# One block of instructions for the second network's odd layer, with its last attention units among the output projection

## The edit

The odd layer's second half moves into the block of its first half, so one list of tiles runs from the even layer's output projection to the end. The last quad's units are placed from the middle of that quad's last product to the first pair of tiles of `mix1`, which run together through the eight steps; the splits of `o` are issued at fixed unit steps (`MixSplit`), and tiles 6 and 7 are split straight from their bank. In the latent attention a unit is transposed three steps behind its scores (two before), with a ring of four tiles of probabilities; the wait for plain queries is one tile at a time; `qr` comes ahead of `kn` from quad 1 on; the rotation is done in quarters of 128 columns. Splits of weights into freed slots come half a tile later, in the latent attention and in the first network's attentions from `chk_q` on.

```diff
-                together = j.together if isinstance(j, TokenJob) else 1
+                together = j.together if isinstance(j, TokenJob) else 2 if (j, u) == (pair, 0) else 1
...
-            few = few or s.job is few_banks
+            few = (few or s.job is few_banks) and not (s.job is pair and s.u == 2)
...
+    def freed_at_once(self, n):
+        return [] if n in self.late else self.freed_by(n)
+
+    def freed_late(self, n):
+
+        return self.freed_by(n - 1) if n - 1 in self.late else []
+
...
-                        hook.scalar(e, n, n + 1)
+                        hook.scalar(e, n, n + 0.5)
+                    for part in self.freed_late(n):
+                        self.split_high(e, part)
+                    for hook in hooks:
...
-                for part in self.freed_by(s.n):
+                for part in self.freed_at_once(s.n):
...
-    SCALE, TURN, VALUES, OUT = 1, 2, 3, 4
-
-    def __init__(self, core, bank, places, queries, keys, values, out, bias, ready, before=None, apart=False):
+    SCALE = 1
+
+    def __init__(self, core, bank, places, queries, keys, values, out, bias, ready, before=None, apart=False, turn=2,
+                 split=None):
         self.core, self.UNITS = core, len(places)
         self.PAIRS = self.UNITS // 8
+        self.TURN, self.VALUES, self.OUT, self.RING = turn, turn + 1, turn + 2, turn + 1
         last, step = places[-1], places[-1] - places[-2]
         self.places = list(places) + [last + step * (n + 1) for n in range(self.OUT + 1)]
         self.queries, self.keys, self.values, self.out, self.bias, self.ready = queries, keys, values, out, bias, ready
-        self.before, self.apart = before, apart
+        self.before, self.apart, self.split = before, apart, split
         self.score, self.turned, self.o_bank = bank[0:2], bank[2:4], bank[4:6]
         self.probs, self.probs_T, self.neg_max, self.sums, self.inverse = core.pair_attention_space
...
-            last = e.transpose(self.turned[n % 2][:, kt * P:(kt + 1) * P], self.probs[:, n % 3, kt * P:(kt + 1) * P],
+            last = e.transpose(self.turned[n % 2][:, kt * P:(kt + 1) * P], self.probs[:, n % self.RING, kt * P:(kt + 1) * P],
...
-                e.wait_ge(*self.multiplied.at(4 * (r + 1)))
-                e.tensor_copy(self.out(r), self.o_bank[r % 2][:, :]).then_inc(self.kept.sem, 1)
+                if self.split and r in self.split.DIRECT:
+                    self.split.low_of_bank(e, r, self.o_bank[r % 2])
+                else:
+                    e.wait_ge(*self.multiplied.at(4 * (r + 1)))
+                    e.tensor_copy(self.out(r), self.o_bank[r % 2][:, :]).then_inc(self.kept.sem, 1)
+            if self.split:
...
-                if m >= 3:
-                    e.wait_ge(*self.turned_p.at(m - 2))
-                e.activation(self.probs[:, m % 3, 0:keys], self.score[m % 2][:, 0:keys], ACT.Exp,
+                if m >= self.RING:
+                    e.wait_ge(*self.turned_p.at(m - self.RING + 1))
+                e.activation(self.probs[:, m % self.RING, 0:keys], self.score[m % 2][:, 0:keys], ACT.Exp,
                              bias=self.neg_max[:, m % 4:m % 4 + 1],
                              accum_out=self.sums[:, m % 4:m % 4 + 1]).then_inc(self.exped.sem, 1)
+            if self.split:
+                r = self.pair_ending(m, self.OUT)
+                if r in self.split.DIRECT:
+                    e.wait_ge(*self.multiplied.at(4 * (r + 1)))
+                    self.split.high_of_bank(e, r, self.o_bank[r % 2])
+                self.split.scalar_step(e, m)
...
-        probs, probs_T = (core.alias(name, [P, 3, T], F32, at + n * 3 * T * 4) for n, name in enumerate(("probs", "probs_T")))
+        probs, probs_T = core.alias("probs", [P, 4, T], F32, at), core.alias("probs_T", [P, 3, T], F32, at + 4 * T * 4)
...
+class MixSplit:
+
+
+    DIRECT = (6, 7)
+
+    def __init__(self, core, src, high, low, steps, free):
+        self.src, self.high, self.low, self.steps, self.free = src, high, low, steps, free
+        self.hi, self.lo = Span(core.sig("split_hi"), KD), Span(core.sig("split_lo"), KD)
+
+    def scalar_step(self, e, m):
+        for k, step in enumerate(self.steps):
+            if m == step:
+                if k == 0:
+                    e.wait_ge(*self.free)
+                e.wait_ge(*self.attention.kept.at(k + 1))
+                e.activation(self.high(k), self.src(k), ACT.Copy).then_inc(self.hi.sem, 1)
+
+    def vector_step(self, e, m):
+        for k, step in enumerate(self.steps):
+            if m == step:
+                e.wait_ge(*self.hi.at(k + 1))
+                e.tensor_tensor(self.low(k), self.src(k), self.high(k).bitcast(F32), ALU.subtract).then_inc(self.lo.sem, 1)
+
+    def high_of_bank(self, e, r, bank):
+        e.activation(self.high(r), bank[:, :], ACT.Copy).then_inc(self.hi.sem, 1)
+
+    def low_of_bank(self, e, r, bank):
+        e.wait_ge(*self.hi.at(r + 1))
+        e.tensor_tensor(self.low(r), bank[:, :], self.high(r).bitcast(F32), ALU.subtract).then_inc(self.lo.sem, 1)
+
+    def ready(self, e, s, k):
+        if s.u == 0:
+            e.wait_ge(*self.lo.at(k + 1))
 
 
...
-        e.tensor_tensor(swapped, swapped, self.sine[:, :], ALU.mult).then_inc(turned.sem, 1)
-        e.tensor_tensor(x, x, self.cosine[:, :], ALU.mult).then_inc(turned.sem, 1)
-        e.wait_ge(*turned.at(2))
-        e.tensor_tensor(x, x, swapped, ALU.add).then_inc(turned.sem, 1)
+        quarters = [slice(t * P, (t + 1) * P) for t in range(NT)]
+        for q in quarters:
+            e.tensor_tensor(swapped[:, q], swapped[:, q], self.sine[:, q], ALU.mult).then_inc(turned.sem, 1)
+            e.tensor_tensor(x[:, q], x[:, q], self.cosine[:, q], ALU.mult).then_inc(turned.sem, 1)
+        e.wait_ge(*turned.at(2 * NT))
+        for q in quarters:
+            e.tensor_tensor(x[:, q], x[:, q], swapped[:, q], ALU.add).then_inc(turned.sem, 1)
 
...
+                if quad:
+                    add(f"qr{quad}", 1, 6, heads(q_b, 6, quad, HD, ROPE))
                 add(f"kn{quad}", 2, 2, heads(kv_b, 2, 2 * quad, 0, HD, 2), group=2)
-                add(f"qr{quad}", 1, 6, heads(q_b, 6, quad, HD, ROPE))
+                if quad == 0:
+                    add(f"qr{quad}", 1, 6, heads(q_b, 6, quad, HD, ROPE))
...
+    g.late = range(first, len(g.subs) - 1)
...
-    names += [f"{s}{quad}" for quad in range(4) for s in (("v",) if quad < 2 else ()) + ("kn", "qr", "qn")]
-    g = Gemm(core, ctx, [J[name] for name in names], norms=("up00", "kv"), few_banks=J["v1"], bank=bank, given=8,
-             few_first=J["mix0a"])
+    names += ["v0", "kn0", "qr0", "qn0", "v1", "qr1", "kn1", "qn1", "qr2", "kn2", "qn2", "qr3", "kn3", "qn3"]
+    split = MixSplit(core, tile_of(o), tile_of(core.AH), tile_of(core.AL), SPLIT_STEPS, core.weights.used.at(J["qn3"].parts[-1].g + 1))
+    J["mix1"].bind(act, split.ready, Residual(core, DN_ALPHA, x_placed))
+    g = Gemm(core, ctx, [J[name] for name in names + odd.names], norms=("up00", "kv", "up10"), few_banks=J["v1"], bank=bank, given=8,
+             few_first=J["mix0a"], pair=J["mix1"])
     states.g = g
     ffn.norms(g, "kv")
...
+        if n % 8 == 0:
+            e.wait_ge(*g.act_of(g.last_sub(J[f"qn{n // 16}"], n // 8 % 2)))
         if n % 16 == 0:
-            e.wait_ge(*g.act_of(g.last_sub(J[f"qn{n // 16}"], 1)))
...
-    for quad in range(1, 4):
-        first = g.start_of(J[f"kn{quad}"])
-        span = [(first + n, t) for n, t in enumerate((1.4, 1.4, 4.1, 4.1, 4.1))]
-        places += places_over(span, 16, 1.4)
-    places += [len(g.subs) + n / 16 for n in range(16)]
+    for quad in range(4):
+        span = [(g.last_sub(J[f"qn{quad}"], 1).n, 4.1)] if quad else []
+        if quad < 3:
+            rotary, keys, plain = (g.start_of(J[f"{s}{quad + 1}"]) for s in ("qr", "kn", "qn"))
+            span += [(rotary, 4.1), (keys, 1.4), (keys + 1, 1.4), (plain, 4.1)]
+            places += places_over(span, 16, 2.0)
+        else:
+            places += [span[0][0] + place for place in LAST_PLACES]
     mla = PairAttention(core, bank[2:8], places, of_quad(qs), of_quad(ks),
-                        lambda kt, head: v[:, kt, HD * head:HD * head + HD], tile_of(o), causal, ready)
-    g.run(states, RopeLoad(rope, states.dve.of("lo3")), ffn.first_norm, ffn.second_norm, kv_norm, RopeFirst(rope), q_norm, rope, mla)
+                        lambda kt, head: v[:, kt, HD * head:HD * head + HD], tile_of(o), causal, ready, turn=3, split=split)
+    split.attention = mla
+    g.late = range(g.start_of(J["v1"]), g.start_of(J["mix1"]))
+    g.run(states, RopeLoad(rope, states.dve.of("lo3")), ffn.first_norm, ffn.second_norm, kv_norm, RopeFirst(rope), q_norm, rope, mla,
+          odd.first_norm, end)
     core.stage_no += 1
+
+
+SPLIT_STEPS = (51, 52, 53, 54, 55, 57)
+LAST_PLACES = [0.5, 0.7, 0.9] + [1.03 + 0.11 * n for n in range(13)]
...
-def odd_out(core, ctx, A, o, out):
-    norm_space(core, ctx)
```

(79 more changed lines are left out.)

## What the kernel has to compute

```python
def odd_mixer(x, positions, w_in, q_norm_g, w_q_b, kv_norm_g, w_kv_b, w_out):
    ...
    q = (rms_norm_2(cq, q_norm_g) @ w_q_b).reshape(B, S, MLA_HEADS, MLA_NOPE + MLA_ROPE)
    kv = (rms_norm_2(ckv, kv_norm_g) @ w_kv_b).reshape(B, S, MLA_HEADS, MLA_NOPE + MLA_V)
    ...
    q_pe = apply_rope(q_pe, cos[:, :, None, :], sin[:, :, None, :])
    k_pe = apply_rope(k_pe, cos, sin)
    o = block_causal_mla_attention(q_nope, q_pe, k_nope, k_pe, v)
    return o.reshape(B, S, MLA_MIX) @ w_out
...
        x = layer_norm(DN_ALPHA * x + h, ln_g[i, 0], ln_b[i, 0])
        x = layer_norm(DN_ALPHA * x + swiglu_ffn(x, ffn_w_gate_up[i], ffn_w_down[i]), ln_g[i, 1], ln_b[i, 1])
```

## Where the time went without the edit

| what | us |
|---|---|
| median of 3 runs (2286.65 to 2289.3) | 2288.2 |
| the profiled execution's own time | 2284.7 |
| its span in the profile | 2283.0 |
| PE busy | 2195.1 (96%) |
| DVE busy | 1035.8 (45%) |
| ACT busy | 842.6 (37%) |
| POOL busy | 240.9 (11%) |

### Its profile

The page is one execution under the profiler, slowest core; times in us unless marked ns, Lnnn a source line. Parts: engine busy times, 40 slices in busy tenths (PEclk is TensorE's granted clock), DMA queues, the critical chain, the costliest instruction groups (busy, mean ns, idle before and its releaser), DMA issues. The chain is left out here.

```text
span 2283.0 us, 34897 instructions
## 1 busy us (share of the span) xinstructions
PE 2195.1 (96%) x14575; PEld 1797.0 (79%) x14575; DVE 1035.8 (45%) x1706; ACT 842.6 (37%) x1480; POOL 240.9 (11%) x300
## 2 busy tenths in 40 slices
PE   8999999999999999979989999999999989999998
PEld 7777668888888887767768888888876669888887
DVE  5343336353444345556456443334545465333335
ACT  5444444342233245234334322222455544222231
POOL 4000000000000011112325000001422104000000
PEclk9999999999999999989999999999999999999999
DMA  5312123233333223200013333333342022333321
GB/s 168 92 47 65 47 56 102 84 93 94 100 98 96 75 84 99 60 20 3 3 39 89 90 113 98 96 94 82 75 95 59 20 82 81 97 110 93 93 92 65
DMA packets 341335, 179.65 MB, mean 79 GB/s; under 512 B 44150, under 2 KB 332068, under 8 KB 341180
## 3 DMA queue, kind: packets, MB, share of 16 engines
q1 hardware_dynamic: 338860, 171.54, 26.7%
q0 software_dynamic: 2320, 5.89, 0.9%
HBM read 172.40 MB, written 2.11 MB: 76 GB/s over the span
## 5 line engine op out<-in xcount | busy, mean ns | idle before, releaser
L436 DVE TENSOR_TENSOR w_lo<-w,w_hi 128x1024 fp32r<-128x1024 f32 (+2 forms) x327 | 397.7, 1218 | 433.2 <-ACT w_hi L429 432.8
L453 PE MATMUL bank<-act_hi,w_hi 128*128 128x512 f32 (+1 forms) x1480 | 562.1, 380 | 11.4 <-DVE act_lo L1063 5.2
L454 PE MATMUL bank<-act_lo,w_hi 128*128 128x512 f32 (+1 forms) x1480 | 542.4, 366 | 0.0
L455 PE MATMUL bank<-act_hi,w_lo 128*128 128x512 f32 (+1 forms) x1480 | 542.3, 366 | 0.0
L429 ACT ACTIVATE w_hi<-w 128x1024 fp32r<-128x1024 f32 (+2 forms) x328 | 336.7, 1029 | 350.9 <-PE bank L455 240.6
L453 PEld LDWEIGHTS bank<-act_hi,w_hi 128*128 128x128 f32 x1480 | 281.2, 190 | 69.8 <-issue 21.2
L455 PEld LDWEIGHTS bank<-act_hi,w_lo 128*128 128x128 f32 x1480 | 281.3, 190 | 45.9
L454 PEld LDWEIGHTS bank<-act_lo,w_hi 128*128 128x128 f32 x1480 | 281.8, 190 | 40.1 <-issue 1.0
L453 PE MATMUL bank<-hid_hi,w_hi 128*128 128x512 f32 (+1 forms) x560 | 206.0, 368 | 0.0
L454 PE MATMUL bank<-hid_lo,w_hi 128*128 128x512 f32 (+1 forms) x560 | 204.3, 365 | 0.0
L455 PE MATMUL bank<-hid_hi,w_lo 128*128 128x512 f32 (+1 forms) x560 | 204.3, 365 | 0.0
(11 more groups left out here) (464 smaller groups left out, 2834.5 us busy)
## 6 DMA issues: line engine op xcount, KB each, us to landing
w<-in_ffn_w_gate_up SPq DMA_DIRECT2D x88, 512.0 KB, 3.9
w<-in_w_in SPq DMA_DIRECT2D x41, 512.0 KB, 3.8
w<-in_w_up SPq DMA_DIRECT2D x32, 512.0 KB, 4.0
w<-in_w_down SPq DMA_DIRECT2D x32, 512.0 KB, 3.9
w<-in_ffn_w_down SPq DMA_DIRECT2D x32, 512.0 KB, 3.9
w<-in_even_w_in SPq DMA_DIRECT2D x28, 512.0 KB, 3.8
w<-in_ffn_w_down SPq DMA_DIRECT2D x16, 384.0 KB, 3.4
w<-in_w_out SPq DMA_DIRECT2D x8, 512.0 KB, 3.9
```

The lines of the kernel that those rows point to most:

```text
L436: e.tensor_tensor(w_lo[:, 0:part.n], w.raw[part.g % w.LOADS][:, 0:part.n], w_hi[:, 0:part.n].bitcast(F32), ALU.subtract).then_inc(w.lo.sem, 1)
L453: e.matmul(s.acc, *first, start=(k == 0), stop=False)
L454: e.matmul(s.acc, *second, start=False, stop=False)
L455: last = e.matmul(s.acc, *third, start=False, stop=(k == kt - 1))
```

## Expected

It took TensorE to set the pace, with only its idle time and slow clock to win: 6.5 + 4 + 0.5 = 11 us, from 2288.2 to about 2277 us, range 2269 to 2284 us.

## On the chip

The edit saved 1.0% of the run time.

The median fell from 2287.43 us (four runs, one more than in the table above) to 2263.88 us, that is by 23.6 us; the ratio is 0.9896 with a 95% interval of 0.9879 to 0.9914, so 19.7 to 27.7 us. The profiled execution took 2263.74 us, its span is 2262.0 us, 21.0 us shorter than before.

What follows compares the result with a forecast made beforehand.

Steps and rivals of the forecast that it cites:

- The late splits of weights in the first network's attentions: First network's attentions, 9 us idle in 260 us: later weight splits alone win perhaps 0.5 us.
- The first three quads: Latent attention, 7.7 us idle: later transposes, waits by tile, earlier rotary queries and later splits win about 4 us.
- that wait in its rows: TensorE's transposes waiting on VectorE's scaling, 7.2 us in the whole latent-attention and projection stretch.
- The last quad and the projection's start: Projection products between the last quad's units: 4.5 + 4.1 + 2 = 10.6 us open, 6.5 us won.
- 4 us of idle time: Last quad and projection: some 4 us stay, about 2 at the last unit's chain, 2 between units and at switches.
- the wait at the pair's last step: Projection's first pair: TensorE waits about 2 us while the last unit is transposed, multiplied and copied into parts.
- The 4.1 us without work and the half clock behind it: Before the projection's first product: 4.10 us idle, then 3.98 us of products at clock 0.50, costing 2 us.
- The rival way to a slower kernel: Projection's first pair: later splits, denser queues and low-part waits eat the gain; about 2292 us; chance of slower 0.04.

## Review

### Why the prediction was wrong

It forecast 11 us, to 2277 us with a floor of 2269; measured were 23.6 us, 2263.88. The sign was right, and so was the idea that only TensorE's idle time and its slow clock can be won, but two terms of the sum were mis-sized, and they are the ones that turned out to be the main cause.

**The late splits of weights in the first network's attentions (half a tile behind the tile that freed the slot), put at 0.5 us, are worth about 6 us.** The prediction saw 9 us of idle time there and gave the change hardly any of it, with no look at what stood in ScalarE's and VectorE's queues ahead of each wait. With the splits put back to the tile's end and the rest of the change kept, the kernel lost 6.2 us by the ratios, and TensorE's idle time between 100 and 300 us was 5.7 us again instead of 0.2. In the kernel before with only the later transposes put in, adding the late splits took it from 2279.64 to 2271.15 us. A split of 1.05 us on ScalarE and 1.23 on VectorE stood between a tile's end and the next unit's maximum; half a tile later it stands behind the exponential.

**The first three quads, put at 4 of 7.7 us of idle time, gave more.** TensorE's idle time from the first to the last copy of plain queries fell from 8.6 to 0.7 us. The stretch went from 128.8 to 121.1 us, 7.7 us, and by the estimate of the work that moved into it 10.7. The third step before the transposes (a unit is transposed three steps behind its scores, not two) is the main cause: put alone into the kernel before it took the stretch from 128.8 to 122.5 us and the kernel from 2288.17 to 2279.64 us; with only two steps in an otherwise full change, the kernel was 6.2 us slower, and TensorE's transposes waited 6.8 us for VectorE's scaling again. The prediction had that wait in its rows (7.2 us in all, 5.0 of it in the first three quads), but halved what it could win, without a reason. It also left out that the clock cost something among the first three quads too: in the kernel before, around a wait of 1.81 us that ended at 1771.1 us, the mean granted clock was 0.86 over 12 us, so part of that ran at its lower level. And it booked under the last quad 1.65 us, from 1818.85 us on, that were a wait for the last copy of plain queries; that wait is gone with the units ahead of the projection's products too, so it is not the interleaving that removed it.

**The last quad and the projection's start, put at 6.5 us, came out at about that size.** The stretch from the last copy of plain queries to the projection's third tile went from 52.2 to 42.2 us, of which 3 us are work that moved out of it: 7.0 us by that estimate. Against the kernel before with the late splits of the first attentions and the third step put in (all else as before), the full change takes 163.3 instead of 170.6 us from the first copy of queries to that tile; of these 7.3 us some 5.3 lie in the last quad and the projection. The prediction let 4 us of idle time stay, and 4.1 us stayed (42.16 less 38.05 us); the wait at the pair's last step, put at 2 us, was 1.4. The 4.1 us without work and the half clock behind it are gone: the products behind that last wait ran at 1.00. Most of this comes with the single block and its early splits of the attention output `o`, and some 2 us with the interleaving of units and products: with the units ahead of the projection's products the gap stays away and the clock at 1.00, TensorE idles 6.1 us instead of 4.1, and the kernel took 2265.26 us, at the same ratio to the kernel before, which cannot resolve 2 us. The early rotary queries, the waits by the tile and the rotation in quarters were not tried by themselves. The one wait of TensorE for rotary queries was 1.9 us before, 0.7 in the trace of the full change, 1.5 to 1.7 in the four kernels that undo one other part of it, and 1.1 and 1.9 in the two without these parts, so no gain from that wait is shown.

**The stages that the change does not touch**, from the end of the first network's attentions to about 1205 us, were put at nothing. In the two profiled executions they took 3.6 us more (904.4 against 900.8 us), which hid part of the gain. With the change in, but the last units ahead of the projection's products, they took 901.2 us, so this is not tied to the change.

So the main cause of the outcome: two re-orderings that keep a unit's chain from standing behind other work, the third step before the transposes and the weight split half a tile later. Alone they took the kernel before from 2288.17 to 2271.15 us, 17.0 of 23.6 us; undone one at a time from the full change they cost 12.4 us together, so their share lies between these two as far as the runs resolve it. The rival way to a slower kernel was that late splits hold up TensorE for want of weights or of the attention output. No wait of a product on a weight's low part is new between 93 and 306 or 1688 and 1890 us; products do wait 1.4 and 1.0 us for low parts of the attention output, less than the 4.1 us of one such wait before.

### What to carry to other kernels

Where a wait stands on a chain of several engines, look at what is queued ahead of the chain's next link on each of them, and price the reordering by the whole of that wait, not by a fraction. Bulk work with a deadline far off (here weights for a later tile) belongs behind the short, urgent links, in the middle of a tile and not at its end. One more stage of delay and one more buffer can be worth as much as a large restructuring: a change of a few lines gave 8.5 us, and all the rest of the change beside the two re-orderings, with the merging of two blocks, 7 to 11.

### What the runs showed of the hardware

The same untouched stages, with the same instructions, took 900.8 us in the trace of the kernel before, 904.4 in that of the kernel after, and 901.2 to 904.6 in those of the six kernels with parts of the change. Windows between the same pieces of work, the first two of the kernel before, the next of the kernel after, the last of the kernel with the units ahead of the projection:

```profile
892.90:995.50 102.60, 97.77 (x673) 78.59 (x671) 45.06 (x94) 25.14 (x40) 14.53 (x32) 1.00 0.21 58
995.50:1110.00 114.50, 96.34 (x1999) 78.85 (x2000) 77.89 (x154) 52.71 (x101) 28.48 (x25) 0.91 0.01 3
```

```profile
886.30:991.50 105.20, 100.31 (x672) 80.61 (x670) 45.08 (x94) 25.12 (x40) 14.53 (x32) 0.97 0.20 56
991.50:1107.40 115.90, 98.00 (x1998) 79.88 (x1999) 77.87 (x153) 52.58 (x100) 28.46 (x25) 0.88 0.01 2
```

```profile
886.70:989.20 102.50, 97.68 (x672) 78.54 (x670) 45.07 (x94) 25.13 (x40) 14.55 (x32) 1.00 0.21 58
989.20:1103.80 114.60, 96.37 (x1998) 78.67 (x1998) 77.62 (x153) 52.73 (x100) 28.51 (x25) 0.91 0.01 3
```

VectorE's and ScalarE's busy time is the same within 0.3 us; TensorE's rises by 2.5 us where its mean clock is 0.97 instead of 1.00, and by 1.7 where it is 0.88 instead of 0.91. The last kernel starts these stages when the kernel after does (886.7 and 886.3 us) and has the clock of the kernel before, and the kernel with splits at once in the first attentions starts as the kernel before (892.5) and took 105.3 us for the first window. So the start of the stage does not decide it. Eight executions of the kernel before, in one job, ran from 2283.95 us at a mean clock of 0.990 to 2291.59 us at 0.985: between executions of one kernel a few us come and go with the clock. The Trainium skill, page "TensorE: Matmul & The Clock Gate", section "What's actually happening", says of the start of a kernel that the number of slow products differs from run to run; in these traces the slow share differs in the middle of the kernel too, with mean clocks of 0.97 to 1.00 and 0.88 to 0.91 for the same work.

Differences under 4 us between two single spans say nothing here, and stretches cut at the same work still differ by up to 2.6 us between kernels with the same code there. TensorE's idle time in a stretch is steadier: between 100 and 300 us it is 5.69 us in the three kernels that split at once there and 0.20 to 0.23 us in the five that split late.
